# Two reorderings in the last turn of a decoder layer's MLP: VectorE takes the last rest before an addition, and ScalarE squares two finished rows among its last roundings

## The diff under test

VectorE, last turn: the first half of the addition of the sixth product (`add_pair(5, 0)`) moves from ahead of the rest `hidden_lo(13)` to behind it. ScalarE, last turn: the squares of the first two finished rows move from behind the turn to both sides of the rounding `hidden_hi(12)`, ahead of `hidden_hi(13)`. No instruction is added or removed.

```diff
@@ scalar, ahead of win_block: last_adds and square_f are moved up here, unchanged @@
+            last_adds = OUT_WIN + 14 * (N_WIN - 1)
+
+            def square_f(p):
+                act.wait_ge(out_free, last_adds + (9 + p // 2 if p < 4 else 9 + p))
+                if p >= 1:
+                    act.wait_ge(f_ss, p)
+                nc.scalar.activation(h_junk[:], h_res[:, DOWN_ORDER[p], :], ACT.Square, accum_out=ss2[:, p:p + 1])\
+                  .then_inc(f_ss, 1)
...
@@ scalar, win_block @@
+                    if s == 24 and not more:
+                        square_f(0)
                     if 15 <= s <= 25:
                         hidden_hi(s - 12)
+                    if s == 24 and not more:
+                        square_f(1)
...
@@ scalar, behind the last turn @@
-            for p in range(4):
-                square_f(p)
+            square_f(2)
+            square_f(3)
             scale_f(0)
             scale_f(1)
...
@@ vector, win_block @@
-                    if s == 25:
+                    if s == 25 and not last:
                         add_pair(ADD_AT.index(s), 0)
                     if 15 <= s <= 25:
                         hidden_lo(s - 12)
-                    if s in ADD_AT and s != 25:
+                    if s in ADD_AT and (s != 25 or last):
                         add_pair(ADD_AT.index(s), 0)
```

More of the change, by code:

```diff
@@ L1843, in _ @@
             win_block(N_WIN - 1, False)
[L1845 to L1852, removed]
             def scale_f(p):
```

## The computation

```python
z = rmsnorm(h, norm_mlp)
h = h + jnp.square(jax.nn.relu(z @ w_up)) @ w_down     # 1024 x 1024, 4096 hidden features
return rmsnorm(h, norm_final)                          # per row: h * rsqrt(mean(h * h) + eps) * norm_final
```

## The kernel as it stood

| what | value |
|---|---|
| time, median of 3 runs | 1489.87 us (1489.4 to 1490.69) |
| the profiled execution: own time, span | 1491.61 us, 1489.6 us |
| granted TensorE clock, mean | 0.996 of full speed |
| busy: PE, DVE, ACT, POOL | 98%, 65%, 35%, 35% |

### Profiler output for the unedited kernel

The page is one execution under the profiler, slowest core; times in us unless marked ns, Lnnn a source line. Parts: engine busy times, 40 slices in busy tenths (PEclk is TensorE's granted clock), DMA queues, the critical chain, the costliest instruction groups (busy, mean ns, idle before and its releaser), DMA issues.

```text
span 1489.6 us, 20639 instructions
## 1 busy us (share of the span) xinstructions
PE 1466.8 (98%) x7019; PEld 1210.4 (81%) x7019; DVE 971.7 (65%) x1911; ACT 518.9 (35%) x1003; POOL 519.7 (35%) x349
## 2 busy tenths in 40 slices
PE   9999999999999999999999999999999999999995
PEld 8887888888888888888888888888888888888884
DVE  6898665552367627676623797685857676767678
ACT  7422322300122212241101332544445444445455
POOL 4000001246333242003433002373737464646556
PEclk9999999999999999999999999999999999999998
DMA  7224534273211111013552001333333333333333
GB/s 222 96 93 137 143 103 128 81 254 107 63 45 43 31 42 57 15 43 113 184 191 71 1 29 50 101 105 113 108 111 102 109 113 107 111 111 107 113 110 137
DMA packets 150934, 149.04 MB, mean 100 GB/s; under 512 B 19104, under 2 KB 109904, under 8 KB 150864
## 3 DMA queue, kind: packets, MB, share of 16 engines
q1 hardware_dynamic: 118048, 107.00, 23.1%
q10 hardware_dynamic: 32816, 41.12, 8.5%
HBM read 126.58 MB, written 21.50 MB: 99 GB/s over the span
## 4 chain that ended last, share of the span: by engine, by line
PE 91%; DVE 5%; ACT 1%; issue 1%; ACTq 1%; DMA 0%; POOL 0%; DVEq 0%
PE acc L817 20%; PE acc L819 20%; PE acc L818 20%; PE aux L817 9%; PE aux L818 8%; PE aux L819 8%; PE aux L1099 1%; PE aux L1092 1%; PE aux L1102 1%; PE aux L982 1%; PE aux L976 0%; PE aux L1087 0%; PE aux L1108 0%; PE aux L1182 0%; DVE w_lo L2064 0%
## 5 line engine op out<-in xcount | busy, mean ns | idle before, releaser
L817 PE MATMUL acc<-z_hi,w_hi 128*128 128x512 f32 x448 | 177.2, 396 | 0.6 <-DVE z_lo L1893 0.6
L819 PE MATMUL acc<-z_hi,w_lo 128*128 128x512 f32 x448 | 174.6, 390 | 0.0
L818 PE MATMUL acc<-z_lo,w_hi 128*128 128x512 f32 x448 | 174.5, 390 | 0.0
L817 PE MATMUL acc<-w_hi,z_hi 128*128 128x512 f32 x384 | 164.4, 428 | 0.0
L819 PE MATMUL acc<-w_hi,z_lo 128*128 128x512 f32 x384 | 150.5, 392 | 0.0
L818 PE MATMUL acc<-w_lo,z_hi 128*128 128x512 f32 x384 | 149.6, 390 | 0.0
L677 POOL CAST w_hi<-stage 128x1024 fp32r<-128x1024 f32 x22 | 28.0, 1271 | 346.1 <-PE acc L819 291.7
L664 POOL TENSOR_SCALAR stage<-stage,nm 128x512 f32<-128x512 f32 x48 | 78.4, 1644 | 168.9 <-PE acc L819 87.3
L785 POOL TENSOR_TENSOR t_raw<-t_raw,p_a 128x512 f32<-128x512 f32 x28 | 38.5, 1375 | 248.7 <-DMA p_a<-in_w_up 155.8
L817 PEld LDWEIGHTS acc<-z_hi,w_hi 128*128 128x128 f32 x448 | 84.1, 188 | 19.9 <-issue 1.5
L819 PEld LDWEIGHTS acc<-z_hi,w_lo 128*128 128x128 f32 x448 | 84.1, 188 | 17.8
(11 more groups left out here) (417 smaller groups left out, 3871.6 us busy)
## 6 DMA issues: line engine op xcount, KB each, us to landing
stage<-in_w_in SPq DMA_DIRECT2D x28, 512.0 KB, 4.9
p_a<-in_w_up SPq DMA_DIRECT2D x56, 256.0 KB, 2.8
p_a<-in_w_down SPq DMA_DIRECT2D x56, 256.0 KB, 2.7
gate_dram<-gate_t ACTq DMA_DIRECT2D x32, 256.0 KB, 2.1
p_b<-in_w_up SPq DMA_DIRECT2D x28, 256.0 KB, 2.7
p_b<-in_w_down SPq DMA_DIRECT2D x28, 256.0 KB, 2.6
x_in<-in_x SPq DMA_DIRECT2D x8, 512.0 KB, 6.5
stage<-in_w_in SPq DMA_DIRECT2D x32, 128.0 KB, 2.3
```

The costliest lines, as they stand in the source:

```text
L817: nc.tensor.matmul(out, s_hi, m_hi_, start=first, stop=False, skip_group_check=partial)
L818: nc.tensor.matmul(out, s_hi, m_lo_, start=False, stop=False, skip_group_check=partial)
L819: return nc.tensor.matmul(out, s_lo, m_hi_, start=False, stop=last, skip_group_check=partial)
```

## Timing with the edit

New time over old: 1.0027, so close to no change.

| | before | after |
|---|---|---|
| time, median | 1489.87 us (9 runs, 1489.4 to 1492.64) | 1493.87 us (9 runs, 1493.54 to 1496.31) |
| ratio of times, 95% interval | 1 | 1.0027 [1.0018, 1.0036] |
| profiled execution: own time, span | 1491.61 us, 1489.6 us | 1493.54 us, 1491.8 us |

The kernel became 4.0 us slower, 0.27%, close to the forecast 1493.7 us.

What follows compares the result with a forecast made beforehand. The end was taken to be set by when VectorE finishes its rests and additions, ahead of the first roots, not by TensorE. Waits of 3.5 us plus 0.5 us idling made 4.0 us: 1493.7 us, range 1490.2 to 1495.3 us.

Steps and rivals of the forecast that it cites:

- The term for these waits: VectorE's last two sums and rests: two of four each wait for most of a 2.33 us GpSimd product, 3.5 us.
- The moved addition: On VectorE, last turn: it idles waiting for the last rounding, and is through about 0.5 us later.
- The gain that was named: TensorE's last product gets its rest about 0.6 us sooner, off the path that sets the end.
- That nothing gives it back: In the tail: nothing behind VectorE's first roots gives back the 4.0 us of delay.
- The other outcome: VectorE's operations get in between GpSimd's products: only 0.5 us idling, 1490.4 us; chance of within 0.2%: 0.3.

## Looking back

### Why the prediction was right

- **The main cause.** The kernel got 4.0 us slower because ScalarE's two early squares released GpSimd's first two products of the final norm (128x1024, 2.33 us each in the kernel before) into the stretch where VectorE writes the last two sums and rests of the last turn. One rest and one sum waited for them, 2.06 and 2.84 us instead of 0.69 us each: 1.37 + 2.15 = 3.52 us. With the whole change kept and GpSimd alone held back until the last rest was written, the kernel took 1490.63 us, not told apart from before (ratio 1.0003 [0.9994, 1.0012]); with GpSimd given two spare products at that place in the otherwise unchanged kernel, it took 1492.59 us (1.0016 [1.0007, 1.0025]). So two such products are enough to make most of the delay, and without them there the waits are gone.
- **The term for these waits** was put at 3.5 us in two waits of 1.7 us each. The mechanism was right and the sum too, but the split was not: the first waited 1.37 us, behind a product that had begun 1.39 us before it; the second, which had to let nearly a whole product pass, 2.15 us. That the two errors cancel to 0.02 us is luck. The forecast read this from two things in the trace of before: the median of the sum was 1.59 us against 0.69 us at its shortest, and a rest ended 0.55 us after the end of a GpSimd operation. The same 0.55 us came back here, behind each of the two products. It did not count that GpSimd's products get longer as well, 2.90 and 2.80 us. And it placed GpSimd's start in the kernel before just past the last rest; in fact it lay 0.12 us ahead of that rest's end (1467.54 against 1467.66), without lengthening it.
- **What the Trainium skill says of it.** The Trainium skill, "SBUF — State Buffer", section "Who interferes with whom", says that a VectorE instruction with two inputs in SBUF contends with a GpSimd instruction that reads SBUF, and that one with at most one SBUF input, outside VectorE's 2-port modes, does not. The traces agree on both: sums and rests, with two SBUF inputs, grew from 0.69 to as much as 2.84 us. The halves of additions to the residual (128x1024), with one input in PSUM (`acc` or `aux`), kept between 1.205 and 1.224 us in all 96 cases of the kernel before, the last, from 1467.58 us on, with GpSimd's product running beside it since 1467.54 (the first two rows: min/median/max in ns):

```profile
L2653 DVE TENSOR_TENSOR h_res<-h_res,acc x54: 1205/1210/1224, 982.7 to 1461.8; 128x1024 f32<-128x1024 f32 x54
L2653 DVE TENSOR_TENSOR h_res<-h_res,aux x42: 1206/1208/1222, 987.4 to 1467.6; 128x1024 f32<-128x1024 f32 x42
...
1467.58 1.22 DVE L2653 TENSOR_TENSOR h_res<-h_res,aux 128x1024 f32<-128x1024 f32 x1
```

- **The moved addition** was priced at 0.5 us: it used to run in VectorE's wait for the last rounding, and behind the rest that wait stays empty. Moved alone, it brought the first roots from 8.31 to 8.87 us behind the start of the fifth product's addition, a piece of work that the change does not touch: 0.56 us. The times could not show it (1.0006 [0.9997, 1.0015]), the traces do. Together 3.52 + 0.56 = 4.08 us, and with the whole change the first roots came 12.39 us behind that addition, 12.39 - 8.31 = 4.08 us later.
- **The gain that was named**, TensorE's last product getting its rest 0.6 us sooner, did not come. Without GpSimd's early products it does: with the addition moved alone the last rest was written 0.57 us sooner. In the whole change the two waits lie ahead of it, and it was written 10.21 us behind the fifth product's addition instead of 7.26 us, 2.95 us later. The forecast had called this step off the path, and so it was: VectorE still waited for none of TensorE's last rows.
- **That nothing gives it back** held as well. ScalarE's first scaling waits for VectorE's roots, and from there scalings, squares and roots follow each other to the end: 17.5 us from the first scaling to the end of the span before (1489.6 - 1472.10) and 17.57 us after (1491.8 - 1474.23). Early squares could not shorten this, as VectorE takes the roots only behind its additions. ScalarE's wait for them grew from 0.96 to 4.01 us.
- **The other outcome** that was named, VectorE getting in between GpSimd's products so that only the idling is left, did not happen. VectorE did get in between them, but at the price of a wait: the starts and ends of the operations fit with both engines taking turns, one operation each, so that the rest ended 0.55 us after the first product and the sum 0.55 us after the second. The turns are read from these times alone; no run tests them by themselves.

### What to carry to other kernels

An operation moved earlier also moves what it releases: before using idle time on one engine, follow its semaphore to the next engine and look at what that engine will now run beside. A sum with both inputs in SBUF can wait for nearly a whole GpSimd operation (here 0.69 us became 2.84 us), so keep long GpSimd operations away from such short VectorE operations on the critical path, or hold them by a wait. Look for this in the durations of instructions: the wait stands inside VectorE's operation, not as idle time ahead of it, and no wait for GpSimd is listed for VectorE in this stretch. And ask what the early result is for: here the roots could not be taken sooner, so early squares had nothing to give.

### What was not expected of the hardware

TensorE, waiting for the last rest, stood idle 3.71 us and then ran its last product in part at the lower of its two clocks. Its first matmul of that product, then the granted clock after, by stretch (window, its length in us, PE busy, granted clock, DMA share, GB/s):

```profile
1468.92 0.47 PE L817 MATMUL acc<-t_b,h_ring 128*128 128x512 f32 x1 [3.71 <-DVE h_ring L2625]
...
1468.90:1470.20 1.30, 1.28 (x5) 0.94 0.06 13
1470.20:1473.20 3.00, 3.00 (x8) 0.50 0.00 0
1473.20:1476.20 3.00, 3.00 (x13) 0.96 0.01 3
```

In the middle stretch the clock was 0.50 of full speed, 1.2 GHz, and its 3.00 us hold 8 matmuls where the next hold 13. The clock did not fall in the gap, where it shows 1.00 (1464.80 to 1468.90): the first 1.30 us of the product still show 0.94. It cost next to nothing here, since VectorE came to the last rows only after TensorE had them. With the squares moved alone, where TensorE idled 4.00 us, the clock was low from the first matmul on, for 13 matmuls, and one row's addition waited 0.20 us for TensorE:

```profile
1468.70:1474.40 5.70, 5.68 (x13) 0.50 0.02 4
...
1474.22 0.69 DVE L2702 TENSOR_TENSOR h_res<-h_res,acc 128x512 f32<-128x512 f32 x1 [0.20 <-PE acc L819]
```
